# A fused decoder block on 8 cores: the retention pass starts with half sections of q and k, four transposes into separate PSUM banks, and another order of the first projections

### What does this kernel compute?

```python
h = rmsnorm(x, norm_mix)
proj = h @ w_in                       # 1024 -> 6424 columns, in sections
rq, rk, rv, rg, nq, kcr, vcr, ksl, vsl, kwn, vwn, ngate, ga, gb = split(proj)
y_a = retention(rq, rk, rv, rg, gn_g) @ w_ret_o
y_b = nsa(nq, kcr, vcr, ksl, vsl, kwn, vwn, ngate, ...) @ w_nsa_o
x = x + (sigmoid(ga) * y_a + sigmoid(gb) * y_b) @ w_out
x = x + conv_ffn(rmsnorm(x, norm_ffn), w_up, conv_w, conv_b, w_down)
out = rmsnorm(x, norm_final)
```

### What does the change do?

The q and k sections of the input weights are laid out and loaded as two halves of 256 columns each (q0, q1, k0, k1), and POOL issues q0 and q1 as soon as the first rows have landed. The four row blocks of tiles 0 and 1 are transposed into four different PSUM banks: psb, the two banks of the mix output and the bank of kv. Tile 0 is squared, scaled, transposed and its q projected ahead of the transposes of tile 1. The values are projected for both tiles with the first half section, then the second; the gates g of tile 1 move into the fill of tile 0, ahead of its first keys. SP stores the hT of tile 0 after two row blocks have been asked for instead of four. The FFN weight casts, issued three at a time behind the squares of a tile, are now issued at three places of each tile. The counts of the load semaphores go up by two accordingly.

```diff
--- before.py
+++ after.py
@@ -21,7 +21,7 @@
     0, 512, 1024, 2048, 3072, 3584, 3712, 3840, 3968, 4096, 4224, 4352, 4376, 5400)
 SEC = {}
 _at = 0
-for _name, _cols in (("q", 512), ("k", 512), ("v0", 512), ("v1", 512), ("g0", 512), ("g1", 512), ("kvA", 512), ("kvB", 280),
+for _name, _cols in (("q0", 256), ("q1", 256), ("k0", 256), ("k1", 256), ("v0", 512), ("v1", 512), ("g0", 512), ("g1", 512), ("kvA", 512), ("kvB", 280),
                      ("ga0", 512), ("ga1", 512), ("nq", 512), ("gb", 1024)):
     SEC[_name] = (_at, _cols)
     _at += 8 * _cols
...
@@ -327,6 +327,8 @@
         gen = banks[0:3]
         pin, po, pk = banks[3], banks[4:6], banks[6]
         wr = self.AR[:].rearrange("p (i k n) -> p i k n", i=6, k=8)
+        wqk = self.AR[:, 0:8192].rearrange("p (i h k n) -> p i h k n", i=2, h=2, k=8)
+        turned = [psb[:]] + [b[:].bitcast(BF16) for b in (po[0], po[1], pk)]
         wkv = [self.KV0[:, 0:4096].rearrange("p (k n) -> p k n", k=8), self.sb("wkvB", [128, 8, 280], BF16)]
         early = [self.KV0[:, 4096 + i * 1024:5120 + i * 1024] for i in range(4)]
         wga = self.WG[:].rearrange("p (h k n) -> p h k n", h=2, k=8)
@@ -373,16 +375,13 @@
             return out
 
 
-        order = [("sq", k // 2, k % 2) for k in range(4)]
-        halves = [project(t) for t in range(2)]
-        for t in range(2):
-            order += [("xn", t, 0), ("xn", t, 1)] + halves[t][0:2]
-        order += [("q", t, hh) for t in range(2) for hh in range(2)]
-        order += [("k", t, hh) for t in range(2) for hh in range(2)]
-        for half in halves:
-            order += half[6:9] + half[11:14]
-        for half in halves:
-            order += half[9:11] + half[14:16]
+        order = [("sq", 0, 0), ("sq", 0, 1), ("xn", 0, 0), ("xn", 0, 1), ("tr", 0, 0), ("tr", 0, 1)]
+        order += [("sq", 1, 0), ("sq", 1, 1), ("xn", 1, 0), ("xn", 1, 1), ("q", 0, 0), ("q", 0, 1), ("tr", 1, 0), ("tr", 1, 1)]
+        order += [("q", 1, 0), ("q", 1, 1), ("k", 0, 0), ("k", 1, 0), ("k", 0, 1), ("k", 1, 1)]
+        order += [("v", 0, 0, 0), ("v", 0, 1, 0), ("zt", 0, 0), ("v", 1, 0, 0), ("zt", 0, 1), ("v", 1, 1, 0)]
+        order += [("v", 0, 0, 1), ("zt", 1, 0), ("v", 0, 1, 1), ("zt", 1, 1), ("v", 1, 0, 1), ("v", 1, 1, 1)]
+        order += [("g", 0, c, half) for half in range(2) for c in range(2)]
+        gates = [("g", 1, c, half) for half in range(2) for c in range(2)]
         for t in range(NTL):
             fill = []
             new = project(t + 1) if 1 <= t < NTL - 1 else []
@@ -406,6 +405,8 @@
             else:
                 fill += ya[0:3] + [("pos", t, 0, 0)] + ya[3:4] + [("pos", t, 0, 1), ("ga", t, 0), ("pos", t, 1, 0), ("ga", t, 1), ("pos", t, 1, 1)]
             fill += [("rot", t, 0), ("ga", t, 2), ("ga", t, 3)]
+            if t == 0:
+                fill = gates + [("key", 0, 0), ("val", 0, 0), ("val", 0, 1), ("key", 0, 1), ("ga", 0, 0), ("rot", 0, 0), ("ga", 0, 1), ("ga", 0, 2), ("ga", 0, 3)]
             core = []
             for c in range(2):
                 core += [("inner", t, c), ("mix", t, c), ("kv", t, c, 0), ("kv", t, c, 1), ("norm", t, c)]
...
@@ -473,19 +474,21 @@
                     sub = lab[2]
                     k = 2 * t + sub
                     pe.wait_ge(s_xn, k + 1)
-                    tr_bank(lab)
+                    if t >= 2:
+                        tr_bank(lab)
+                    dst = turned[k if t < 2 else 0]
                     for kc in range(8):
-                        ins = eng.transpose(out=psb[:, kc * 128:(kc + 1) * 128], in_=xn[k % 2][:, kc * 128:(kc + 1) * 128], identity=ident[:])
+                        ins = eng.transpose(out=dst[:, kc * 128:(kc + 1) * 128], in_=xn[k % 2][:, kc * 128:(kc + 1) * 128], identity=ident[:])
                     ins.then_inc(s_tr, 1)
                 elif kind in ("q", "k"):
                     hh = lab[2]
                     bank = gen_bank(lab)
                     h_ready(t)
-                    self.landed(pe, 1 if kind == "q" else 2)
+                    self.landed(pe, (1 if kind == "q" else 3) + hh)
                     for dh in range(2):
-                        sec, col = (0 if kind == "q" else 1), (2 * hh + dh) * 128
+                        sec, col = (0 if kind == "q" else 1), dh * 128
                         for kc in range(8):
-                            ins = eng.matmul(bank[:, dh * TT:(dh + 1) * TT], lhsT=wr[:, sec, kc, col:col + 128], rhs=hTs[b][:, kc, :], start=(kc == 0), stop=(kc == 7))
+                            ins = eng.matmul(bank[:, dh * TT:(dh + 1) * TT], lhsT=wqk[:, sec, hh, kc, col:col + 128], rhs=hTs[b][:, kc, :], start=(kc == 0), stop=(kc == 7))
                     ins.then_inc(s_gen, 1)
                 elif kind in ("v", "g"):
                     c, half = lab[2], lab[3]
@@ -493,7 +496,7 @@
                     cs = slice(c * 128, (c + 1) * 128)
                     bank = gen_bank(lab)
                     h_ready(t)
-                    self.landed(pe, (3 if kind == "v" else 5) + half)
+                    self.landed(pe, (5 if kind == "v" else 7) + half)
                     for kc in range(8):
                         ins = eng.matmul(bank[:, :], lhsT=hTs[b][:, kc, cs], rhs=wr[:, sec, kc, :], start=(kc == 0), stop=(kc == 7))
                     ins.then_inc(s_gen, 1)
...
@@ -623,7 +627,8 @@
                     if t >= 2:
                         act.wait_ge(s_gen, gi[("ga", t - 2, 3)])
                         act.wait_ge(s_h[b], 16 * (t // 2))
-                    eng.copy(out=hTs[b][:, :, sub * 128:(sub + 1) * 128], in_=psb[:].rearrange("p (k j) -> p k j", k=8)).then_inc(s_ta, 1)
+                    src = turned[2 * t + sub if t < 2 else 0]
+                    eng.copy(out=hTs[b][:, :, sub * 128:(sub + 1) * 128], in_=src.rearrange("p (k j) -> p k j", k=8)).then_inc(s_ta, 1)
                 elif kind == "q":
                     hh = lab[2]
                     act.wait_ge(s_po, 2 * (t - 1))
@@ -802,7 +807,11 @@
                 return self.w_in[:, at:at + 8 * cols]
 
             us = self.wup_scr.rearrange("f p n -> (f p) n")
-            names = ("q", "k", "v0", "v1", "g0", "g1")
+            names = ("q0", "q1", "k0", "k1", "v0", "v1", "g0", "g1")
+            homes = [self.AR[:, i * 2048:(i + 1) * 2048] for i in range(4)] + [self.AR[:, i * 4096:(i + 1) * 4096] for i in range(2, 6)]
+            pool.wait_ge(s_x[0], 16)
+            for i in range(2):
+                self.load(pool, i, homes[i], section(names[i]))
             for lab in order:
                 kind, t = lab[0], lab[1]
                 if kind == "sq":
@@ -810,25 +819,23 @@
                     pool.wait_ge(s_sq, k + 1)
                     pool.settle(eng.tensor_scalar(out=ss[k % 4][:], in0=ss[k % 4][:], scalar1=EPS, scalar2=None, op0=ALU.add))
                     eng.tensor_tensor(out=ss[k % 4][:], in0=ss[k % 4][:], in1=mhalf[:, 0:1], op=ALU.pow).then_inc(s_rs, 1)
-                    if k in (0, 3):
-                        pool.wait_ge(s_x[k], 16)
-                        for i in (range(0, 2) if k == 0 else range(2, 6)):
-                            self.load(pool, i, self.AR[:, i * 4096:(i + 1) * 4096], section(names[i]))
+                    if k == 1:
+                        for i in range(2, 4):
+                            self.load(pool, i, homes[i], section(names[i]))
                     if k == 3:
+                        for i in range(4, 8):
+                            self.load(pool, i, homes[i], section(names[i]))
                         for i, name in enumerate(("kvA", "kvB")):
-                            self.load(pool, 6 + i, wkv[i][:].rearrange("p k n -> p (k n)"), section(name))
+                            self.load(pool, 8 + i, wkv[i][:].rearrange("p k n -> p (k n)"), section(name))
                         for i in range(2):
-                            self.load(pool, 8 + i, wga[:, i, :, :].rearrange("p k n -> p (k n)"), section(("ga0", "ga1")[i]))
+                            self.load(pool, 10 + i, wga[:, i, :, :].rearrange("p k n -> p (k n)"), section(("ga0", "ga1")[i]))
                         for i in range(2):
-                            self.load(pool, 10 + i, wro[:, i, :, :].rearrange("p k n -> p (k n)"), self.w_ret_o[:, i * 4096:(i + 1) * 4096])
-
-                    if 2 <= t < 10:
-                        kc, h = t - 2, lab[2]
-                        rows = slice((2 * kc + h) * 176, (2 * kc + h + 1) * 176)
-                        self.load(pool, 12 + 3 * kc + h, us[rows, :], self.w_up[rows, :])
-                        if h == 1:
-                            rows = slice(kc * 352, (kc + 1) * 352)
-                            self.load(pool, 14 + 3 * kc, self.wdn_scr[rows, :], self.w_down[rows, :])
+                            self.load(pool, 12 + i, wro[:, i, :, :].rearrange("p k n -> p (k n)"), self.w_ret_o[:, i * 4096:(i + 1) * 4096])
+
+                    if 3 <= t < 11 and lab[2] == 0:
+                        kc = t - 3
```

(25 more changed lines are left out.)

### Where does the old version spend its time?

One profiled execution on the slowest core, in us unless ns is written; L12 is line 12 of the kernel. 1 busy time (PEld: TensorE's weight loads), 2 busy tenths in 40 slices (PEclk: granted clock), 3 DMA queues, 4 the chain that ended last, 5 costly groups with the idle time before them and its releaser, 6 DMA issues. The chain is left out here.

```text
span 2415.9 us, 60872 instructions; the slowest of 8 cores (2412.1 to 2415.9 us)
## 1 busy us (share of the span) xinstructions
PE 2352.6 (97%) x20984; PEld 1742.1 (72%) x20984; DVE 1382.7 (57%) x3109; ACT 1323.8 (55%) x3151; POOL 371.7 (15%) x539
## 2 busy tenths in 40 slices
PE   6999999999999899999999999999999999999998
PEld 4778777778878666766667666777777777777776
DVE  2445445445444566676766665666666655555565
ACT  3445445445444777777777774444444444444444
POOL 1112112111111222222323231000000000000000
PEclk9999999999999999999999999999999999999999
DMA  9955655736428423223222227511111111111110
GB/s 183 173 113 92 108 114 90 111 93 103 93 74 207 124 69 104 86 89 98 63 87 66 81 72 243 168 45 45 45 45 50 49 45 45 45 45 45 44 45 36
DMA packets 189851, 213.38 MB, mean 88 GB/s; under 512 B 113968, under 2 KB 159152, under 8 KB 185552
## 3 DMA queue, kind: packets, MB, share of 16 engines
q1 hardware_dynamic: 185872, 171.63, 24.9%
q0 software_dynamic: 3680, 37.87, 12.4%
HBM read 182.28 MB, written 82.35 MB: 110 GB/s over the span
## 5 line engine op out<-in xcount | busy, mean ns | idle before, releaser
L1568 ACT ACTIVATE s_pe<-psf 128x512 bf16<-128x512 f32 x824 | 442.4, 601 | 123.8 <-PE psf L1474 81.7
L1929 PE MATMUL psf<-s_wdn,s_uT 128*128 128x512 bf16 x1408 | 306.5, 379 | 0.0
L1951 ACT COPY psf<-s_halo 128x2 f32<-128x2 f32 x308 | 50.2, 163 | 376.0 <-PE psf L1917 373.2
L1929 PEld LDWEIGHTS psf<-s_wdn,s_uT 128*128 128x128 bf16 x1408 | 137.7, 98 | 162.7
L1998 DVE SCALAR_TENSOR_TENSOR s_t<-psf,s_cw,s_t 128x256 f32<-128x256 f32 x352 | 169.5, 481 | 88.0 <-ACT s_t L1954 85.0
L1961 ACT ACTIVATE s_ge<-s_t,s_cb 128x256 f32<-128x256 f32 x352 | 178.7, 508 | 54.1 <-DVE s_t L1999 53.1
L1999 DVE SCALAR_TENSOR_TENSOR s_t<-psf,s_cw,s_t 128x256 f32<-128x256 f32 x352 | 170.3, 484 | 37.8 <-DVE s_t L1998 1.4
L1954 ACT ACTIVATE s_t<-psf,s_cw 128x256 f32<-128x256 f32 x352 | 169.1, 480 | 0.5
L1489 PEld LDWEIGHTS bank<-s_VS,s_pe 128*128 128x128 bf16 x2176 | 123.2, 97 | 60.3 <-issue 4.7
L1722 POOL TENSOR_TENSOR s_ONS<-s_ONS,s_ft 128x256 f32<-128x256 f32 x128 | 97.3, 760 | 383.6 <-DVE s_ft L1675 383.6
L2006 DVE TENSOR_TENSOR s_uT<-s_ge,psf 128x256 bf16<-128x256 f32 x352 | 144.7, 411 | 7.6 <-ACT s_ge L1961 7.1
(11 more groups left out here) (297 smaller groups left out, 4886.6 us busy)
## 6 DMA issues: line engine op xcount, KB each, us to landing
s_xt<-x SPq DMA_DIRECT2D x32, 512.0 KB, 3.4
x_scr<-s_xt SPq DMA_DIRECT2D x32, 512.0 KB, 4.0
wup_scr<-w_up POOLq DMA_DIRECT2D x16, 704.0 KB, 13.9
s_X<-x SPq DMA_DIRECT2D x16, 512.0 KB, 21.4
s_late<-x SPq DMA_DIRECT2D x16, 512.0 KB, 21.2
ma_scr<-s_maT SPq DMA_DIRECT2D x16, 512.0 KB, 15.7
s_maTN<-ma_scr SPq DMA_DIRECT2D x32, 256.0 KB, 4.5
s_WO<-x_scr SPq DMA_DIRECT2D x16, 512.0 KB, 6.5
```

Of the source, the lines that this page charges most:

```text
L1568: eng.activation(out=pe_[(p - 1) % 7][:], in_=scb[(p - 1) % 3][:, :], func=AF.Exp, scale=0.125).then_inc(s_exp, 1)
L1929: ins = eng.matmul(pd[:, :], lhsT=uT[:, fc, sub * 128:(sub + 1) * 128], rhs=wdn[:, fc, half * 512:(half + 1) * 512], start=(fc == 0), stop ...
```

### How long did it take before?

| what | us |
|---|---|
| median of 3 runs (2416.05 to 2427.24) | 2417.82 |
| the profiled execution, its own time | 2417.4 |
| span of its slowest core, core 1 | 2415.9 |
| spans of the 8 cores | 2412.1 to 2415.9 |
| PE busy, whole span | 2352.6 (97%) |
| DVE busy | 1382.7 (57%) |
| ACT busy | 1323.8 (55%) |
| POOL busy | 371.7 (15%) |

### What was predicted before the run?

The start was taken as bound by TensorE once it has weights, until then by arriving rows and weights; 3 us of lead plus 2.5 us of inner-score wait gave about 5.5 us, or 2412 us, range 2406 to 2419.

### What happened to the run time?

About level: a run takes 0.21% more time than it did.

| what | before | after |
|---|---|---|
| median us of all runs taken together (13 of each) | 2417.04 | 2422.39 |
| lowest us | 2415.81 | 2420.39 |
| span of the slowest core in the profiled execution, us | 2415.9 | 2420.9 |
| spans of the 8 cores, us | 2412.1 to 2415.9 | 2410.0 to 2420.9 |
| mean of the 8 spans, us | 2414.4 | 2415.8 |

The ratio is 1.0021, with a 95% interval of 1.0013 to 1.0029: slower by some 5 us, where 5.5 us faster was forecast. The comparison leaves out executions in which one die ran at a lower clock than the other; they are in the medians.

The account below looks back on a forecast made before the run.

Parts of the forecast that it names:

- later casts of the FFN weights run where PE is full, and moving them should give nothing: Retention pass after the start: PE is busy throughout, so moving these weight casts was forecast to gain nothing.
- the lead is about 4 us, not 8: Start of the retention pass: tile 0's q near 18 us, but tile 1 still waits until about 25 us.
- The queue starts about 2 us earlier: Weight loads at the start: earlier rows of tile 2 take part of the rate, so 2 to 3 us of lead survive.
- half of the wait for the inner scores goes: Mix of tiles 0 and 1: four gate projections between them hide about half of a 5.0 us wait.
- The size, 5.5 us for all that: Whole change: 3 us of surviving lead plus 2.5 us from the inner scores, about 5.5 us faster.
- The way to the other side: Start: earlier transfers and rows starve each other, row blocks land 3 us later, the gate section 4 us later, 2421 us.

### Why was the prediction wrong?

The kernel became 0.2% slower, 2422.39 us against 2417.04 us, where 2412 us was forecast, and the cause is the part of the change that the prediction dismissed: the FFN weight casts spread over each tile.

- **The step that failed: "later casts of the FFN weights run where PE is full, and moving them should give nothing".** That PE is full was true, but it is not the question. The spread pushed the last three FFN casts into the tile, from about 455 to 510 us, in which 2 MB of compression weights are cast as well. The busy share of the DMA engines in that stretch rose from 0.63 to 0.98 (0.59 to 0.69 before and 0.92 to 0.99 after over the eight cores). The 512 KB store of maT (the gated output of the retention, stored once a tile from a single buffer), issued by another queue, took 45.0 to 49.4 us instead of 16.5 to 18.2 us on the cores that stopped, and 32.1 to 33.7 us on the others. The kernel gives that store 36.4 us, until DVE wants its one buffer again. On five of eight cores PE then stood for 5.3 to 9.8 us. With the casts put back alone the kernel took 2415.24 us, without the stop. With the spread put alone on the old kernel it took 2421.98 to 2424.65 us, with the stop on four cores. With the compression casts and those behind them moved one tile on it took 2415.5 us, and with a second buffer for maT and the collision left as it was, 2414.52 us; in neither did any core stop. All four point to one chain: casts meet, the store is late, DVE waits for the buffer, PE for the bank.
- **The stop costs more than its length.** On core 4 PE did nothing from 511.9 to 521.65 us. From 515 to 520 us the granted clock was 0.52 and from 520 to 525 us 0.50, which is the lower of its two levels (1.2 GHz) for nearly all of both stretches; the first 16 matmuls took 3.57 us against 1.91 us at full clock. Counted from the first matmul of tile 2's retention core to the end, the five cores that stopped took 6.2 to 10.5 us longer than the mean of the three others, each 0.6 to 1.1 us more than its wait.
- **The start, "the lead is about 4 us, not 8".** Held: the q projection of tile 0 was forecast near 18 us and began at 16.1 to 17.9 us, that of tile 1 at about 25 us and began at 24.5 to 26.7 us, in the mean of the eight cores 3.8 us earlier than before.
- **"The queue starts about 2 us earlier", so that only 2 to 3 us of the lead outlast the wait for the last gate section; and half of the wait for the inner scores goes.** Both parts missed, in opposite directions. The lead was not lost: the two sections of the weights of v landed when they had before (34.95 us in the mean both times, then 41.5 and 41.1 us), and the wait for the last gate section, 0.2 to 3.3 us on five cores before, was 0.2 us on one. The wait for the inner scores fell only from 4.6 to 3.8 us in the mean, with a new wait of 1.9 us for ScalarE's copy of the keys beside it, so this part gave nothing. At the first matmul of tile 2's retention core the cores stood 4.7 us earlier in the mean, near the forecast 5.5 us because the two misses offset each other.
- **The size, 5.5 us for all that.** Too large, even with the spread taken out again. In the profiled executions the mean of the cores fell from 2414.4 to 2410.5 us, but single executions before had means from 2412.0 to 2417.4 us. Over all executions compared, that mean fell from 2413.2 to 2411.4 us, 1.8 us, and the ratio of the times, 0.9995 (0.9983 to 1.0008), can't be told from 1. How far a core leads varies: that first matmul of tile 2's core stood anywhere from 133.0 to 135.7 us, and the slowest core is the one measured.
- **The way to the other side** was looked for in the wrong place: rows and weights starving each other in the first 80 us, with 2421 us. The number was near by luck; the stop was 430 us later. The range, 2406 to 2419 us, had no room for it.

Why does a cast hold up a store? The traces show POOL's queue with 512 packets of 8.5 KB in the mean (4.33 MB) and 89.1% of the engines' time over 45 us, and SP's with 1006 packets of 1.2 KB (1.17 MB) and 9.9%. That is 0.891 x 45 x 16 / 512 = 1.25 us of one engine for a cast packet and 0.07 us for one of SP's. The Trainium skill, in "DMA: Bandwidth & Descriptors", section "Queues, rings and completion order", says that each DMA engine takes turns between the queues that have work, a whole packet at a time. The trace agrees in direction only: nearly all the time goes to the queue whose packets take 1.25 us, but SP's queue moved two packets for each cast packet and not one. No run here changed the size of the packets, so this part is argued and not shown, and it does not say why the same load made the store late on some cores and not on others.

### What carries over to other kernels?

Moving transfers that are off the critical path is not free: list what each queue holds in every tile after the move, the tile in which one series ends and the next begins above all, and compare each store's time to landing with the time until its buffer is wanted again. A single buffer behind a store is a deadline (here 36.4 us, met at 18.2 and at 33.7 us, missed at 45.0 us), and a second buffer, or a pause between two series of casts, takes it away. Where the slowest of several cores is the metric, look at every core's span first: two groups of cores mean an event that hits some of them, and a lead in the mean is not yet one in the slowest. A gain of 2 us is not read from one execution of each kernel: here one pair of executions said 3.9 us and all of them together 1.8 us.

### What did the runs show of the hardware?

- Before, SP's queue moved 2.49 MB in 45 us beside 2.16 MB of casts from float32 to bfloat16, at a DMA share of 0.66; with 4.33 MB of casts it moved 1.17 MB in 45 us, at a DMA share of 1.00. Twice the casts more than halved the other queue.
- The same store of 512 KB in the same program took 32.1 to 33.7 us on three cores and 45.0 to 49.4 us on five in one execution. The order of issue on the core itself does not decide it: on core 2 (33.7 us) and core 4 (49.4 us) POOL and SP issued the same transfers within 0.5 us of each other from 455 to 501 us.
- It goes by neighbours. Take the cores in pairs, 0 and 1, 2 and 3, 4 and 5, 6 and 7. In the 17 executions compared of the two kernels with the stop (the change, and the spread alone) 57 of the 68 pairs had exactly one core that ended after 2415.5 us; pairs of 0 and 2, 1 and 3, 4 and 6, 5 and 7 give 39. In the three profiled executions in which the casts meet, the core that issued the store later than its neighbour was the one with the longer store in 11 of 12 pairs (37.2 to 47.1 us against 30.8 to 33.7 us); in the twelfth the two issued it 0.12 us apart, and both took over 46 us. What the two share was not tested, so the cause stays open.
- A store issued by SP can stand 27.9 us in its issue (the next one, at 528.17 us, took 0.52 us).
